# Order of the first loads and place of the router's weight requests in a two-block kernel

### What does this kernel compute?

```python
h = concatenate([meta, x], axis=1)                  # 16 + 256 rows
hn = rmsnorm(h, norm1_g)
proj = hn @ w_in                                    # 1024 x 6144, split into q, f, i, og, lx, ly, ga, gb
# ... two recurrent branches, gated merge, output projection; h = h + mix
hf = rmsnorm(h, norm2_g)
group_logits = hf @ w_group + b_group               # 1024 x 4
exp_logits = einsum('nd,gde->nge', hf, w_router) + b_router   # 4 groups x 8 experts
# top-1 group, top-2 experts in it, then SwiGLU experts; h = h + ffn
# second layer: dilated attention, spatial gating, SwiGLU; final norm
```

### What was edited?

SyncE asks for row tile 0, the first half of the first weight unit, row tile 1, and then the second half. TensorE turns tile 0 ahead of the gain, starts on the first four steps of unit "i", turns tile 1 in the middle of the unit's first product, and turns the remaining vectors behind that product; the wait for the scaled rows is taken by halves. ScalarE's five requests for the router's weights move from behind the move of unit "i" to behind the last square root of the first block.

```diff
@@ -409,8 +409,10 @@
             def load(s, src, dst):
                 sp.dma_start(dst, src).then_inc(S(f"landed{s}"), 16)
 
-            for t in range(NT):
+            def load_rows(t):
                 sp.dma_start(h[:, t, :], A["x"][0, t * P:(t + 1) * P, :]).then_inc(S(f"x_in{t + 1}"), 16)
+
+            load_rows(0)
             for u, name in enumerate(B1_UNITS):
                 s = u % RING
                 if u >= RING:
@@ -418,6 +420,7 @@
                 if u == 0:
                     sp.dma_start(w3(s, KC)[:, 0:4, :], w1[:, 0:4, W1_COL[name]:W1_COL[name] + 512]) \
                         .then_inc(S("half_landed"), 16)
+                    load_rows(1)
                     load(s, w1[:, 4:8, W1_COL[name]:W1_COL[name] + 512], w3(s, KC)[:, 4:8, :])
                 elif name in W1_COL:
                     load(s, w1[:, :, W1_COL[name]:W1_COL[name] + 512], w3(s, KC))
@@ -621,17 +624,18 @@
                         last.then_inc(S("norm_turned"), 1)
 
             pe.wait_ge(S("pool_chain"), 3)
-            pe.wait_ge(S("gain_loaded"), 16)
-            tr(bank[7][:, 0:8], vecrows[0:8, :], ident[0:8, 0:8]).then_inc(S("vec_turned"), 1)
-            for t in range(NT):
+
+            def turn_x(t):
                 pe.wait_ge(S(f"x_in{t + 1}"), 16)
                 for half in range(2):
                     for c in range(4):
                         k = 4 * half + c
                         last = tr(bank[2 * t + half][:, c * P:(c + 1) * P], h[:, t, k * P:(k + 1) * P], ident[:, :])
                     last.then_inc(S("x_turned"), 1)
-            pe.wait_ge(S("vec_loaded"), 16 * (len(VEC_ROWS) - 1))
-            tr(bank[6][:, 0:NVR], vecrows[0:NVR, :], ident[0:NVR, 0:NVR]).then_inc(S("vec_turned"), 1)
+
+            turn_x(0)
+            pe.wait_ge(S("gain_loaded"), 16)
+            tr(bank[7][:, 0:8], vecrows[0:8, :], ident[0:8, 0:8]).then_inc(S("vec_turned"), 1)
 
             n_out = [0]
 
@@ -689,13 +693,17 @@
             pe.wait_ge(S("half_landed"), 16)
             for t in range(NT):
                 b = out_bank()
-                pe.wait_ge(S("x_scaled"), 2 * (t + 1))
                 for k in range(KC):
                     if t == 0 and k == 4:
+                        turn_x(1)
                         take1(0)
+                    if k % 4 == 0:
+                        pe.wait_ge(S("x_scaled"), 2 * t + k // 4 + 1)
                     last = mm(b[:, :], rT[:, k, t * P:(t + 1) * P], w3(0, KC)[:, k, :], start=(k == 0), stop=(k == KC - 1))
                 last.then_inc(S("projected"), 1)
                 if t == 0:
+                    pe.wait_ge(S("vec_loaded"), 16 * (len(VEC_ROWS) - 1))
+                    tr(bank[6][:, 0:NVR], vecrows[0:NVR, :], ident[0:NVR, 0:NVR]).then_inc(S("vec_turned"), 1)
                     turn_meta()
                     spread_rstd(0)
                     pe.wait_ge(S("x_scaled"), 2 * NT)
@@ -1419,10 +1427,6 @@
                 act.wait_ge(S("norm_rstd"), 2 + t)
                 evac(v1[:, t, :], ACT.Copy, scale=stat[:, 16 + t:17 + t])
             evac(v1[:, 2, :], ACT.Copy)
-            act.dma_start(rw[:, :, 0:4], A["w_group"][0].rearrange("(p k) e -> p k e", k=KC)).then_inc(S("rw_loaded"), 16)
-            for g in range(GROUPS):
-                act.dma_start(rw[:, :, 4 + EPG * g:4 + EPG * (g + 1)],
-                              A["w_router"][0, g].rearrange("(p k) e -> p k e", k=KC)).then_inc(S("rw_loaded"), 16)
             for c in range(4):
                 evac(sf[:, c, :], ACT.Sigmoid, n=TT,
                      extra=lambda src: A_(kk[:, c, :], src, ACT.Sigmoid, scale=-1.0))
@@ -1493,6 +1497,10 @@
                 evac(gb[:, 4 + c, :], ACT.Sigmoid, n=T)
             act.wait_ge(S("root_args"), 2)
             A_(lrut, lrut, ACT.Sqrt).then_inc(S("root"), 1)
+            act.dma_start(rw[:, :, 0:4], A["w_group"][0].rearrange("(p k) e -> p k e", k=KC)).then_inc(S("rw_loaded"), 16)
+            for g in range(GROUPS):
+                act.dma_start(rw[:, :, 4 + EPG * g:4 + EPG * (g + 1)],
+                              A["w_router"][0, g].rearrange("(p k) e -> p k e", k=KC)).then_inc(S("rw_loaded"), 16)
             act.wait_ge(S("merged"), KC)
             act.dma_start(g2b, A["norm2_g"].partition_broadcast(P).rearrange("p a b -> p (a b)")).then_inc(S("g2_loaded"), 16)
```

### What did one profiled run look like?

One profiled execution on the slowest core, in us unless ns is written; L12 is line 12 of the kernel. 1 busy time (PEld: TensorE's weight loads), 2 busy tenths in 40 slices (PEclk: granted clock), 3 DMA queues, 4 the chain that ended last, 5 costly groups with the idle time before them and its releaser, 6 DMA issues.

```text
span 1239.5 us, 13490 instructions
## 1 busy us (share of the span) xinstructions
PE 1059.2 (85%) x5800; PEld 682.4 (55%) x5800; DVE 430.0 (35%) x810; ACT 197.6 (16%) x404; POOL 17.5 (1%) x51
## 2 busy tenths in 40 slices
PE   7899999998956666564747589999999999999997
PEld 4688988865321212121212134444688859999743
DVE  4324253714200000000000037764464355656634
ACT  2223316101000000000000011222333101111101
POOL 1000000000000000000000000000000000000000
PEclk9899999999986877887878799999999999999999
DMA  9733226675999999999999997355432426553400
GB/s 343 243 136 102 104 101 227 252 313 243 388 429 425 429 429 425 429 428 427 427 429 426 415 387 292 138 199 205 171 136 69 136 68 197 161 200 141 170 0 34
DMA packets 89814, 318.40 MB, mean 257 GB/s; under 512 B 8852, under 2 KB 34568, under 8 KB 79000
## 3 DMA queue, kind: packets, MB, share of 16 engines
q1 hardware_dynamic: 81840, 314.58, 64.8%
q10 hardware_dynamic: 7912, 2.92, 1.0%
HBM read 316.44 MB, written 1.05 MB: 256 GB/s over the span
## 4 chain that ended last, share of the span: by engine, by line
PE 66%; DMA 26%; DVE 2%; ACTq 2%; SPq 2%; another core or an unknown queue 1%; ACT 1%; issue 0%; POOL 0%; POOLq 0%; DVEq 0%
DMA arena<-in_w_gate 19%; PE bank L651 12%; PE bank L1253 11%; PE bank L1119 9%; PE bank L1340 5%; PE bank L905 5%; PE bank L1093 4%; DMA arena<-in_w_down 3%; PE bank L1215 2%; PE bank L815 2%; PE bank L834 2%; PE bank L827 2%; DMA ring<-in_w_in 2%; SPq L410 2%; ACTq L1424 1%; PE bank L943 1%
## 5 line engine op out<-in xcount | busy, mean ns | idle before, releaser
L905 PE MATMUL bank<-arena 128*32 128x512 f32 x336 | 129.4, 744 | 48.6 <-DMA ring<-in_w_up 48.6
L651 PE MATMUL bank<-arena,ring 128*128 128x256 f32 (+1 forms) x704 | 159.2, 387 | 5.4 <-ACT arena L1410 5.4
L651 PEld LDWEIGHTS bank<-arena,ring 128*128 128x128 f32 x704 | 134.8, 193 | 27.9 <-issue 7.1
L905 PE MATMUL bank<-ring,arena 128*32 128x512 f32 x448 | 129.4, 743 | 0.0
L905 PE MATMUL bank<-extra,arena 128*32 128x512 f32 x112 | 64.3, 740 | 65.3 <-DMA arena<-in_w_gate 65.3
L2097 DVE TENSOR_TENSOR h<-h,bank 128x512 f32<-128x512 f32 x8 | 5.5, 688 | 271.1 <-PE bank L905 258.6
L943 PE MATMUL bank<-arena 128*32 128x512 f32 x224 | 60.8, 704 | 35.1 <-DMA arena<-in_w_down 34.6
L1119 PE MATMUL bank<-ring,arena 128*128 128x512 f32 x200 | 87.1, 593 | 0.0
L905 PEld LDWEIGHTS bank<-arena 128*32 128x32 f32 x336 | 31.0, 133 | 95.3 <-issue 95.3
L1253 PE MATMUL bank<-arena,ring 128*128 128x128 f32 x704 | 82.6, 275 | 0.2 <-DVE arena L1743 0.2
L1253 PEld LDWEIGHTS bank<-arena,ring 128*128 128x128 f32 x704 | 80.5, 192 | 0.6 <-DVE arena L1743 0.6
(11 more groups left out here) (385 smaller groups left out, 1414.1 us busy)
## 6 DMA issues: line engine op xcount, KB each, us to landing
ring<-in_w_in SPq DMA_DIRECT2D x26, 2048.0 KB, 15.7
ring<-in_w_gate SPq DMA_DIRECT2D x16, 2048.0 KB, 39.8
arena<-in_w_up SPq DMA_DIRECT2D x16, 2048.0 KB, 35.2
ring<-in_w_up SPq DMA_DIRECT2D x16, 2048.0 KB, 44.1
arena<-in_w_down SPq DMA_DIRECT2D x14, 2048.0 KB, 36.0
ring<-in_w_down SPq DMA_DIRECT2D x14, 2048.0 KB, 39.5
extra<-in_w_gate SPq DMA_DIRECT2D x8, 2048.0 KB, 34.1
arena<-in_w_gate SPq DMA_DIRECT2D x8, 2048.0 KB, 47.5
```

Source lines behind the costliest of these rows:

```text
L651: last = mm(b[:, 0:n], w3(s, KC)[:, k, m * P:(m + 1) * P], hn[:, k, lo:lo + n], start=(k == 0), stop=(k == KC - 1))
L905: last = mm(bank[b][e * CAP:(e + 1) * CAP, :], main.xgT[:, k, e * CAP:(e + 1) * CAP], w[e][:, k, :], start=(k == 0), stop=(k == KC - 1))
```

### How long did it take before?

| what | value |
|---|---|
| median of 3 runs | 1240.03 us (1239.35 to 1240.23) |
| profiled execution, its own time | 1241.35 us |
| its span | 1239.5 us |
| TensorE busy | 1059.2 us, 85% |
| VectorE, ScalarE, GpSimd busy | 430.0, 197.6, 17.5 us |
| mean granted TensorE clock | 0.931 |
| transfers | 318.40 MB, mean 257 GB/s |
| chain that ended last | TensorE 66%, DMA 26%, ScalarE's requests 2%, SyncE's requests 2% |

### What was expected?

The prediction took TensorE to set the pace in the first block and summed 5.4 + 2.7 + 1.5 = 9.6 us, so 1240.0 - 9.6 = 1230.4 us. It forecast 1230.5 us, range 1227.5 to 1234.5.

### Faster or slower?

Faster: a run takes 0.77% less time than it did.

The changed kernel takes 1230.62 us (median of 4 runs, 1229.74 to 1230.70) against 1240.13 us (4 runs) before: ratio 0.9923, 95% interval [0.9909, 0.9937], 9.5 us. Against 19 further runs of the kernel before, with a median of 1239.72 us, it is 9.1 us.

A forecast was written before the change was run, and what follows sets the result against it.

The forecast's parts named there:

- The stop, 5.4 us: First block: TensorE's wait for an eviction by ScalarE, held by the router's weight requests, should go entirely, saving 5.4 us.
- The clock behind the stop, 2.7 us: First block, after TensorE's wait for ScalarE: 36 matmuls ran slow below full clock; 74 ns each, 2.7 us, should return.
- The start, 1.5 us: Kernel start: turning the vectors behind the first product removes a 1.6 us wait; counted 1.5 us, as weights may be late.
- The router's requests fit into their new place: ScalarE's idle 52.97 us before 278.64: even 17.37 us of issue and a 15.8 us landing fit there.
- The rival: Expert stream: the router's 4096 small pieces delay it by more than 10 us, giving about 1244 us; chance of slower 0.04.

### Why was the prediction right, and where one term was too large?

The main cause of the gain is that ScalarE, which moves TensorE's products out of the four banks, no longer stands for 17 us at the router's weight requests, so TensorE no longer stops for 5.41 us at about 44 us and no longer runs at a lower granted clock behind that stop. With the requests moved alone the kernel took 1231.43 us, 8.3 us less than the 1239.72 us before.

- **The stop, 5.4 us: right.** The wait of 5.41 us is gone from the trace. That it came from the hold of ScalarE and not from the traffic is shown from both sides: with the same requests in the same stretch, but made by SyncE, the kernel took 1230.66 us and TensorE had no stop; with 15 copies on ScalarE in their place, and no request there, a stop of 4.1 us came back and the kernel took 1237.97 us.
- **The clock behind the stop, 2.7 us: right.** The lead at 74 us is 8.81 us; without the stop's 5.41 us and the start's 0.64 us, 2.76 us are left. In the kernel before, the granted clock was 0.85 in the stop and 0.59 in the 6.3 us behind it, and TensorE did 17 matmuls there; after the change it was 1.00, with 31. From the end of the stop to the first turning of keys the kernel before took 23.92 us; the changed kernel took 21.15 us for the same work (its 36.08 us from the start of unit "f", less the 14.93 us that the kernel before needed up to the stop). With the copies the clock was 0.80 in the 7.3 us behind the stop, and the first block ended 1.8 us later than the stop and a slightly later start explain. The Trainium skill, "TensorE: Matmul & The Clock Gate", section "Part 1: The HAM clock gate", has the clock at 1.2 GHz once the engine has been idle and at 2.4 GHz when it is kept busy; the traces agree, with means between 0.5 and 1 where a stretch holds both levels.
- **The start, 1.5 us: this term was mis-sized; it measured about 0.7 us.** The step said that taking away the 1.6 us wait for the vectors saves nearly that. The products of tile 0, with the vectors' turning now behind them, end at 18.85 us instead of 19.49, 0.64 us earlier, and with the requests moved, the start's order is worth 0.8 us (1231.43 against 1230.62). The step allowed for a wait of the first four steps for their weights, but left only 0.1 us for it: the first product waits 1.1 us of its own, for VectorE's scaled rows and the first weights. It also runs at the slow pace with which TensorE begins, as the lines of the weight loads below show.
- **The router's requests fit into their new place, behind the first block's last square root: right.** They take 8.3 us of issue from 213 us on and land in 6.0 us (median), while ScalarE's next work is at 269.83 us; the first block's last product keeps its whole lead.
- **The rival, that the small pieces delay the experts' stream: not seen.** TensorE's waits for the experts' weights are 149.5 us after against 148.5 us before, in the three large groups of its waits view together. The prediction's 1244 us for this rival doesn't follow from its own terms: 10 us on top of 1230.4 are 1240.4 us, and no row gives the rest.

TensorE's timeline has the end of tile 0's products, first before, then after, where the vectors' turning comes last (start, us, engine, line):

```profile
11.01 8.48 PE L696 MATMUL bank<-ring,arena 128*128 128x512 f32 x16
```

```profile
18.59 0.26 PE L706 MATMUL bank<-ident,arena 116*128 116x116 f32 x1
```

The weight loads of the first products start 0.85 us apart at first and 0.43 us apart later (start, us, engine, line; the idle time in brackets). The kernel before:

```profile
12.74 0.34 PEld L696 LDWEIGHTS bank<-ring,arena 128*128 128x128 f32 x1 [0.52 <-issue]
13.59 0.34 PEld L696 LDWEIGHTS bank<-ring,arena 128*128 128x128 f32 x1 [0.52 <-issue]
14.18 0.19 PEld L696 LDWEIGHTS bank<-ring,arena 128*128 128x128 f32 x1 [0.25 <-issue]
14.61 0.19 PEld L696 LDWEIGHTS bank<-ring,arena 128*128 128x128 f32 x1 [0.24 <-issue]
```

The kernel after:

```profile
11.89 0.33 PEld L702 LDWEIGHTS bank<-ring,arena 128*128 128x128 f32 x1 [0.52 <-issue]
12.74 0.33 PEld L702 LDWEIGHTS bank<-ring,arena 128*128 128x128 f32 x1 [0.52 <-issue]
13.42 0.19 PEld L702 LDWEIGHTS bank<-ring,arena 128*128 128x128 f32 x1 [0.35 <-issue]
13.85 0.14 PEld L633 LDWEIGHTS bank<-ident,h 128*128 128x128 f32 x1 [0.24 <-issue]
```

The pace rises at about 14.2 us before and 13.4 us after. Before that, each product costs twice as much, and the change fills the former wait with such products: its first 8 take 6.10 us, its next 8 3.60 us. The work left behind the rise is nearly the same (5.3 us before, 5.4 us after), so the gain is what the rise moved. The waits give the same sum: they fell from 1.56 to 1.08 us, TensorE's first instruction came 0.23 us earlier (5.12 against 5.35), and up to the unit "f" TensorE was busy for 22.5 us before and 22.6 after. The new wait is thus enough to explain the small gain, and what the slow pace took for itself isn't settled. When the pace rises does matter: in the kernel with the start's order alone it rose at 12.5 us, and unit "f" began 1.11 us earlier than before, while the three other traces with the new start have it 0.47 to 0.78 us earlier.

The start's order alone brought nothing: 1240.44 us, ratio 1.0005 [0.9995, 1.0015]. TensorE came to the stop sooner, but the requests then held ScalarE for 18.91 us and the stop grew from 5.4 to 6.9 us. Even so its first block ended 0.64 us earlier in the trace, because less was lost behind the stop (22.85 us up to the first turning of keys, against 21.15 without a stop, so 1.7 us instead of 2.8); the lead went in the routing behind the first block, which took 15.88 us instead of 14.60 with the granted clock at 0.73. The start's order was worth 0.8 us without the stop and nothing with it; why the routing was slower is open.

The traces give 8.8 us at the end of the first block; the medians differ by 9.1 to 9.5 us. The sum of 9.6 us thus came close to the time partly because the start was set too high and a remainder of 0.3 to 0.7 us was not in the sum. The remainder isn't settled. In the profiled execution of the kernel before, the first gather for the experts ran at a granted clock of 0.73 and took 5.47 us, in that of the changed kernel at 1.00 and 3.84 us. That execution (1241.35 us) lies 1.6 us above the median of the further runs, so it can't stand for all of them.

### What carries over to other kernels?

Requests for many small pieces don't belong in the program of an engine that empties TensorE's banks, unless that engine has a long idle stretch there: read the issue time of each request in the timeline, and move the request to an idle place or an idle engine. A stop of TensorE costs its length and a stretch at a lower clock behind it (here 5.4 + 2.8 us, 4.1 + 1.8 us and 6.9 + 1.7 us, so the second part doesn't grow with the first), so look at the granted clock behind each wait. A wait at the very start is worth less than its length where another wait takes its place. A gain ahead of a stop whose end is set by something else can make that stop longer, so follow it in the trace to a point well behind the stop.

### What did the runs show that was not expected?

- The issue time of the same five requests, 5120 pieces in all, isn't fixed: the last four took 17.37 and 18.91 us from ScalarE in their old place, with the transfer engines' share at 1.10 and 1.11 meanwhile, 10.02 us from SyncE at a share of 0.88, and 7.67 us from ScalarE from 214 us on at 0.97. The Trainium skill, "Perfetto Trace Analysis", section "What 'DMA-bound' means", takes an issuing engine's solid slices for the making of descriptors and not for the movement of data; the number of pieces alone doesn't explain these times, as it is the same in all four, and neither does the share alone. No run here shows whether the making of descriptors is what sets them.
- Behind the first block, where TensorE has little to do during the routing, the clock also fell in three profiled executions, all of kernels with a stop near 45 us: 0.73 in the kernel before (303 to 309.4 us), 0.73 with the start's order alone (290 to 302 us), 0.66 with the copies (292 to 302 us). In the changed kernel and in that with SyncE's requests it stayed at 1.00. With the copies, the first block ended 6.1 us later than in the changed kernel, but the whole kernel took 7.35 us more, so some 1.3 us arose here; with the start's order alone it was as much (15.88 us from the first block's last product to the gather, against 14.60 before). Whether the earlier stop has to do with it, or only the moment at which this stretch comes, was not tried.
- The profiler's granted clock is 1.00 in the first 14 us too, although the products there go at half their later pace, so at the start the spacing of the weight loads tells more than that column.
